# Two reorderings in a hybrid decoder trunk: the merged half's transposes two steps later, and a gate's first low half ahead of the states

## The edit

The transposes of the merged value's first half come after six of the eight steps of `ya`'s second product instead of after four (a step is three matmuls; the first four steps are the first 128 tokens). And in both layers VectorE makes `low(1, 0)` ahead of `states(0)`, and `low(1, 1)` in the middle of `states(0)`, where `low(1, 0)` was.

```diff
@@ TensorE
                         token_major([("ya", l, n, t) for t in range(TT)], u_hi, u_lo, CT_,
-                                    between={(0, 4): lambda: merged_columns(l, 0)} if n == 1 else None)
+                                    between={(0, 6): lambda: merged_columns(l, 0)} if n == 1 else None)
@@ VectorE, layer 0
                     decays()
-                    states(0, (1, 0))
-                    low(1, 1)
+                    low(1, 0)
+                    states(0, (1, 1))
```

## What the kernel has to compute

```python
proj = hn @ w_in[i]
u_conv, u_ssm = proj[..., :c0], proj[..., c0:c1]
g_a, g_b = jnp.split(jax.nn.sigmoid(proj[..., c1:]), 2, axis=-1)   # the gates, 2 x 1024 columns
y_a = conv_branch(u_conv, ...)      # depthwise conv, LayerNorm, swish, then @ w_conv_pw
y_b = ssm_branch(u_ssm, ...)        # complex diagonal states by a scan, y = Re(C h) + D u, gelu, @ w_ssm_glu
h = h + (g_a * y_a + g_b * y_b) @ w_out[i]
...                                 # cross-attention; dense or top-2-of-8 expert SwiGLU
```

## The kernel as it stood

| what | value |
|---|---|
| median of 3 runs | 1831.29 us (1829.67 to 1832.43) |
| the profiled execution: its own time, its span | 1830.47 us, 1828.7 us |
| TensorE, VectorE, ScalarE busy, share of the span | 97%, 83%, 62% |
| one low part of 1 MB (VectorE), one high part (ScalarE) | 2.29 us, 1.92 us |
| layer 0: VectorE's states start, first low of gate 1 | 141.74 us, 148.75 to 151.0 us |
| layer 0: TensorE's gate 1, conv product, gate 2 | 151.19, 163.60, 170.32 us |
| layer 1: VectorE, first part of states(0), both lows, second part | 643.54 to 650.55, to 655.1, to 659.4 us |
| layer 1: VectorE, states(1) | 661.62 to 672.7 us |
| layer 1: TensorE's gates 0 and 1, y, the next product | 645.36, 669.37, 680.76 us |
| granted TensorE clock 151.2 to 154.0 us, and 263.3 to 266.7 us | 0.50, 0.52 |
| granted TensorE clock 145.0 to 148.4 us, and 268.0 to 271.0 us | 1.00, 1.00 |

### Its profile

The page is one execution under the profiler, slowest core; times in us unless marked ns, Lnnn a source line. Parts: engine busy times, 40 slices in busy tenths (PEclk is TensorE's granted clock), DMA queues, the critical chain, the costliest instruction groups (busy, mean ns, idle before and its releaser), DMA issues.

```text
span 1828.7 us, 26103 instructions
## 1 busy us (share of the span) xinstructions
PE 1771.2 (97%) x8723; PEld 1484.0 (81%) x8723; DVE 1515.0 (83%) x1828; ACT 1132.6 (62%) x1283; POOL 81.5 (4%) x163
## 2 busy tenths in 40 slices
PE   7999989999999999999999999999999999999997
PEld 7587779878888888798888888888888888888886
DVE  6789676587776997755999989989999899998998
ACT  5234335454444324453878878878878787887875
POOL 4000001001000000010100000000000000000100
PEclk9999999999999999999999999999999999999999
DMA  7364535387755456354999999999999999999993
GB/s 244 117 217 175 184 116 173 116 281 220 276 190 168 166 196 219 125 176 175 386 404 375 404 373 381 384 356 409 379 370 392 371 392 381 359 402 375 383 401 149
DMA packets 192999, 519.32 MB, mean 284 GB/s; under 512 B 9336, under 2 KB 56840, under 8 KB 191640
## 3 DMA queue, kind: packets, MB, share of 16 engines
q1 hardware_dynamic: 184640, 491.29, 72.8%
q0 software_dynamic: 7280, 25.73, 3.9%
q10 hardware_dynamic: 1000, 1.27, 0.2%
HBM read 491.52 MB, written 26.74 MB: 283 GB/s over the span
## 4 chain that ended last, share of the span: by engine, by line
PE 83%; DVE 9%; ACT 3%; DMA 2%; issue 2%; POOL 0%; ACTq 0%; DVEq 0%; POOLq 0%; SPq 0%
PE ps L859 23%; PE ps L861 23%; PE ps L860 23%; DVE w_lo L725 3%; PE ps L917 2%; PE ps L897 2%; ACT w_hi L722 1%; PE ps L862 1%; PE ps L864 1%; PE ps L863 1%; PE ps L1308 1%; DMA ring<-in_w_in 1%; DVE w_lo L746 1%; PE ps L1191 1%; PE ps L1174 1%
## 5 line engine op out<-in xcount | busy, mean ns | idle before, releaser
L859 PE MATMUL ps<-w_hi,x_hi 128*128 128x512 f32 x1272 | 502.4, 395 | 9.7 <-DVE w_lo L725 7.4
L861 PE MATMUL ps<-w_hi,x_lo 128*128 128x512 f32 x1272 | 496.9, 391 | 0.0
L860 PE MATMUL ps<-w_lo,x_hi 128*128 128x512 f32 x1272 | 496.8, 391 | 0.0
L746 DVE TENSOR_TENSOR w_lo<-ring,w_hi 128x1024 fp32r<-128x1024 f32 x288 | 333.5, 1220 | 12.6 <-DVE a_lo L2502 5.1
L859 PE MATMUL ps<-w_hi,a_hi 128*128 128x512 f32 x752 | 298.9, 397 | 9.1 <-DVEq L1803 3.4
L722 ACT ACTIVATE w_hi<-ring 128x2048 fp32r<-128x2048 f32 x103 | 196.5, 1915 | 179.1 <-PE ps L861 98.7
L725 DVE TENSOR_TENSOR w_lo<-ring,w_hi 128x2048 fp32r<-128x2048 f32 x103 | 235.3, 2291 | 81.1 <-ACT w_hi L722 76.4
L743 ACT ACTIVATE w_hi<-ring 128x1024 fp32r<-128x1024 f32 x284 | 283.8, 1056 | 23.9 <-PE ps L861 22.5
L861 PE MATMUL ps<-w_hi,a_lo 128*128 128x512 f32 x752 | 294.4, 392 | 0.0
L860 PE MATMUL ps<-w_lo,a_hi 128*128 128x512 f32 x752 | 294.2, 391 | 0.0
L859 PEld LDWEIGHTS ps<-w_hi,x_hi 128*128 128x128 f32 x1272 | 239.9, 189 | 61.9 <-issue 7.5
(11 more groups left out here) (335 smaller groups left out, 1856.6 us busy)
## 6 DMA issues: line engine op xcount, KB each, us to landing
ring<-in_moe_w_gate_up SPq DMA_DIRECT2D x104, 1024.0 KB
trigT<-in_moe_w_gate_up SPq DMA_DIRECT2D x64, 1024.0 KB
ring<-in_moe_w_down SPq DMA_DIRECT2D x40, 1024.0 KB
v<-in_moe_w_gate_up SPq DMA_DIRECT2D x32, 1024.0 KB
trigT<-in_moe_w_down SPq DMA_DIRECT2D x32, 1024.0 KB
ring<-in_w_in SPq DMA_DIRECT2D x28, 1024.0 KB
memT<-in_moe_w_gate_up SPq DMA_DIRECT2D x24, 1024.0 KB
memT<-in_moe_w_down SPq DMA_DIRECT2D x24, 1024.0 KB
```

The costliest lines, as they stand in the source:

```text
L746: self.eng.tensor_tensor(lo, src, hi.bitcast(F32), ALU.subtract).then_inc(low_done[self.who], 1)
L859: pe.matmul(o, hi, w_h, start=start, stop=False)
L860: pe.matmul(o, hi, w_l, start=False, stop=False)
L861: return pe.matmul(o, lo, w_h, start=False, stop=stop)
```

## Expected

TensorE is busy for 97% of the span, so time moves only where it waits or runs at half clock after a wait. 4.3 + 1.0 - 0.6 + 1.2 = 5.9, so 1831.3 becomes 1837.2 us, range 1833.0 to 1841.0.

## Timing with the edit

Change in run time: +0.76%.

The changed kernel takes 1845.13 us (median of 4 runs, 1842.79 to 1850.63) against 1831.71: ratio 1.0076, 95% interval 1.0063 to 1.0088, so about 13.9 us slower (11.5 to 16.1). The profiled execution took 1842.79 us, its span is 1840.6 us, 11.9 over the span before. It was the quickest of the four; the slowest, 1850.63 us, had a mean granted TensorE clock of 0.982 against its 0.990.

The account below looks back on a forecast made before the run.

Parts of the forecast that it names:

- The late states: Layer 1's gate: second states ready at about 679.6 instead of 672.7 us, so the next product comes about 4.3 us later.
- The half clock on the second y half: Layer 1, TensorE after its wait for the second states: half clock adds up to 1.7 us, taken as 1.0.
- the merged half: Both layers: wait of 2.55 us shrinks to 1.2, idle time moves ahead of the output product at half clock; 1.2 lost.
- layer 0's gate: Layer 0, gate products: the 2.75 us wait goes, but later splits come 1.9 us later; gain 0.6 us.

## Afterwards

### Why the prediction had the way right and the size wrong

The forecast was slower by 5.9 us, 1837.2 with a range up to 1841.0; the time is 1845.1.

**The main cause is the reordering in layer 1.** Made alone it costs 10.6 us (7.5 to 13.7) of the 13.9. It puts a split of gate weights ahead of the states, and the split's input is not there: ScalarE's high part waits for a load, and VectorE stands idle for 7.02 us in which it used to work on the states. The second states come at 680.2 instead of 672.7 us, and TensorE waits for them with the second half of y. Of the 11.1 us that TensorE is behind in the trace after the product that follows y, 4.9 are that waiting. The other 6.2 are the clock: behind the wait of 2.90 us TensorE was granted 0.50 (1.2 GHz) until past 693 us, so the second y half took 10.3 us instead of 5.4, and the product behind it fell back another 1.3. With the wait filled by 24 transposes whose results nobody reads the same reordering cost 6.4 us (4.0 to 9.0), and the whole change 7.0 instead of 13.9, with the states nearly as late (6.9 us in its trace, and 7.5 in that of the changed kernel). The Trainium skill, page "TensorE: Matmul & The Clock Gate", section "Loop structure matters more than you think", shows a wait of 8 us behind which the next matmul runs at the low clock. The trace agrees for a shorter wait, with 0.50 behind 2.90 us, though of two waits of 2.91 us ahead of the output product only one was followed by 0.50.

**The late states.** The prediction had them ready at 679.6 and TensorE 4.3 us behind when the next product starts. They were ready at 680.2, as the load landed 0.5 us later than before. The second y half starts 5.6 us late (680.31 against 674.67), and the waits alone put the next product 4.9 us behind, since that product used to stand 0.7 us for its own weights (0.56 in its row). So the mechanism held and the term was 0.6 us too small. One wait was missed, without a price: y starts with a wait of 1.26 us for an accumulator bank that VectorE's second states must first have read, where the prediction had that half only 0.4 us later. It takes its time from the wait behind it, which was 2.90 us and not the forecast 4.4, and the second half comes when the states are ready in either case.

**The half clock on the second y half.** This step failed. The prediction took 1.0 us, at most 1.7, since the one wait it had looked at was followed by half clock for three us. Here it lasted 13 us, through ten us of narrow matmuls (64 columns) that had run at full clock in the kernel before. It took 4.9 us in y and 1.3 behind it, 6.2 in all, so this term alone was 5.2 us too small. That is most of the miss of 8.0. The late states were 0.6 short, the merged half 1.7 short and layer 0's gate 1.0 off the other way; the 1.5 us that are left lie within the intervals.

**Layer 0's gate.** The prediction had TensorE start gate 1 without its wait of 2.75 us and give most of it back at gate 2, 0.6 us gained; made alone, 1.6 (0.0 to 3.5), and 0.3 in the trace of the whole change by the second half of the gate product behind it. The early start of 2.3 us is returned in waits of 0.89, 1.04 and 0.78 us, since VectorE idles 1.9 us for the early split's input and everything behind it comes later.

**The merged half.** The prediction had the shorter wait ahead of the transposes come back ahead of the output product, with half clock on it. This held: the wait ahead of the transposes shrank from 2.55 to 1.18 us, and the idle time came back as 2.92 us right ahead of the output product, which starts at the time that VectorE's unbroken chain sets (267.80 against 267.92). The size was short: 1.2 forecast, 2.9 (1.3 to 4.8) measured with this edit alone. Within the intervals all of it is half clock on the output product: with 24 such transposes in the wait the time was that of the kernel before, ratio 0.9994 (0.9985 to 1.0002). In the trace of the whole change this part cost less, 1.1 us in layer 1 (from 11.0 to 12.1 us behind) and nothing in layer 0, where the clock stayed at 1.00.

The three parts measured alone add up to 11.9 us (10.6 + 2.9 - 1.6), and the whole to 13.9 (11.5 to 16.1), which agree within their intervals. Where the slower executions of the changed kernel, up to 1850.6 us, lost their time isn't shown, since only the quickest has a trace; their lower mean clock (0.982 to 0.989 against 0.990) points to more half clock.

### What to carry to other kernels

Before an operation is moved ahead in an in-order engine, read when its own input is ready: an early split whose weights are still being loaded stops all that stands behind it. When a change makes or moves a wait of some us on TensorE, price the work behind the wait at half clock for as long as or longer than the wait (about three us ahead of products of 512 columns, 13 us ahead of y's 64 columns here), and ask where it lies: the same idle time was free ahead of work that had slack and cost 2.9 us in two layers ahead of work that had nearly none (0.3 us). Cheap transposes that fill such a wait are a good test of which half of a loss is the clock.

### What was not expected of the hardware

- Half clock outlasted the wait by far. Behind 2.90 us of waiting it held for 13 us of unbroken matmuls, ten us of them with 64 columns each, and in another execution of nearly the same program (layer 1's gate changed alone) from 683 to past 697 us. The same narrow matmuls ran at 1.00 for 5.3 us before the change, and do so again when the wait is filled. No run changed the width of the work behind the wait, so why the clock stayed down so long is open.
- Behind waits of the same length the clock didn't always fall, nor at once. Of two waits of 2.91 us ahead of the output product in the changed kernel, the one in layer 0 was followed by 1.00 and the one in layer 1 by 0.50 for about three us; with the transposes moved alone both were followed by half clock, 1.5 us after the matmuls had begun again.
